# One-core hybrid transformer kernel: two heads in turns in the RWKV triangle products, convolution taps begun earlier, smaller reorderings

**Trace summary.** The page is one execution under the profiler, slowest core; times in us unless marked ns, Lnnn a source line. Parts: engine busy times, 40 slices in busy tenths (PEclk is TensorE's granted clock), DMA queues, the critical chain, the costliest instruction groups (busy, mean ns, idle before and its releaser), DMA issues. The chain is left out here.

```text
span 4094.1 us, 50797 instructions
## 1 busy us (share of the span) xinstructions
PE 3665.5 (90%) x21926; PEld 2344.3 (57%) x21926; DVE 1937.7 (47%) x2570; ACT 841.1 (21%) x1198; POOL 113.2 (3%) x96
## 2 busy tenths in 40 slices
PE   7999999899999999997969955699997739999996
PEld 3444478445777666766854423499996714444442
DVE  4334434424667777765444976655665360000001
ACT  2000000212444444432020124312211200000001
POOL 0000000000000000000000001100110000000000
PEclk9999999999999999998989976699998869999998
DMA  3011120210000000002030003410101417788785
GB/s 135 31 52 41 47 87 0 100 39 31 32 32 32 16 32 32 32 21 103 1 119 31 31 6 87 171 41 22 41 22 72 197 71 280 295 314 325 293 316 215
DMA packets 72916, 393.62 MB, mean 96 GB/s; under 512 B 5392, under 2 KB 35344, under 8 KB 54160
## 3 DMA queue, kind: packets, MB, share of 16 engines
q1 hardware_dynamic: 68112, 373.91, 23.5%
q0 software_dynamic: 4608, 16.78, 1.6%
HBM read 344.00 MB, written 46.66 MB: 95 GB/s over the span
## 5 line engine op out<-in xcount | busy, mean ns | idle before, releaser
L1212 PE MATMUL ps<-sb_ht,sb_ring 128*128 128x512 f32 x1024 | 444.5, 592 | 3.4 <-PEq L154 3.1
L2870 PE MATMUL ps<-sb_zt,sb_scr 128*128 128x512 f32 x1024 | 442.3, 592 | 1.1 <-ACT sb_scr L2934 1.1
L516 PE MATMUL ps<-sb_scr 128*128 128x256 f32 (+1 forms) x1248 | 408.6, 483 | 0.0
L2870 PEld LDWEIGHTS ps<-sb_zt,sb_scr 128*128 128x128 f32 x1024 | 194.5, 190 | 245.8 <-issue 244.4
L1212 PEld LDWEIGHTS ps<-sb_ht,sb_ring 128*128 128x128 f32 x1024 | 193.3, 190 | 241.6 <-issue 241.6
L516 PEld LDWEIGHTS ps<-sb_scr 128*128 128x128 f32 x1248 | 237.0, 190 | 162.2 <-issue 143.0
L516 PE MATMUL ps<-sb_ht,sb_scr 128*128 128x512 f32 (+1 forms) x736 | 273.6, 518 | 0.0
L516 PE MATMUL ps<-sb_ht,sb_ring 128*128 128x512 f32 x544 | 250.0, 605 | 16.6 <-PEq L154 16.6
L2870 PE MATMUL ps<-sb_ring,sb_scr 128*128 128x512 f32 x512 | 227.4, 597 | 9.8 <-DMA sb_ring<-in_expert_gate 7.4
L1315 PEld LDWEIGHTS ps<-sb_ring,sb_ht 128*128 128x128 f32 x2048 | 231.2, 192 | 7.7 <-issue 7.7
L2960 DVE TENSOR_SCALAR sb_scr<-ps,sb_par 128x1024 f32<-128x1024 f32 x16 | 20.5, 1284 | 450.6 <-PE ps L2870 450.6
(11 more groups left out here) (434 smaller groups left out, 5666.3 us busy)
## 6 DMA issues: line engine op xcount, KB each, us to landing
sb_ring<-in_expert_gate SPq DMA_DIRECT2D x32, 2048.0 KB, 14.4
sb_zt<-in_expert_up SPq DMA_DIRECT2D x32, 2048.0 KB, 18.1
sb_zt<-in_expert_down SPq DMA_DIRECT2D x32, 2048.0 KB, 7.5
sb_ring<-in_hgrn_heads SPq DMA_DIRECT2D x16, 1536.0 KB, 6.8
sb_ring<-in_pool_in SPq DMA_DIRECT2D x8, 2048.0 KB, 8.1
sb_zt<-rwkv_operands SPq DMA_DIRECT2D x16, 768.0 KB, 5.7
sb_ring<-in_mix_in SPq DMA_DIRECT2D x5, 2048.0 KB, 8.7
sb_scr<-in_x SPq DMA_DIRECT2D x16, 512.0 KB, 7.5
```

Of the source, the lines that this page charges most:

```text
L516: last = nc.tensor.matmul(out, lhsT=lhs[:, k, :], rhs=rhs[:, k, :], start=k == 0 and not add, stop=k == kt - 1, skip_group_check=add)
L1212: last = nc.tensor.matmul(M.ps[:, unit, half * 512:(half + 1) * 512], lhsT=w[:, k, cols], rhs=M.ht[:, k, half * 512:(half + 1) * 512], sta ...
L2870: last = nc.tensor.matmul(M.ps[:, unit, j * 512:(j + 1) * 512], lhsT=lhs[:, k, :], rhs=ww[:, k, :], start=k == 0, stop=k == KD - 1)
```

**Old kernel.**

| | before |
|---|---|
| median of 3 runs | 4101.25 us (4097.66 to 4103.22) |
| the profiled execution | 4095.84 us, span 4094.1 us |
| TensorE busy (matmul / weight load) | 90% / 57% |
| VectorE, ScalarE, GpSimd busy | 47%, 21%, 3% |
| mean granted TensorE clock | 0.942 of full speed |

**Reference program.**

```python
def conformer_conv(pc, conv_w, conv_b, ln_g, ln_b):
    val, gate = jnp.split(pc, 2, axis=-1)
    u = val * jax.nn.sigmoid(gate)
    u = lax.conv_general_dilated(          # 31 taps, one filter for each of 384 channels
        u, conv_w[:, None, :], (1,), padding=[(15, 15)],
        dimension_numbers=('NWC', 'WIO', 'NWC'), feature_group_count=CONV_WIDTH) + conv_b
    ...

def wkv7_scan(r, w, k, v, kk, a, reverse):     # 6 heads of 64, both directions
    def step(state, inp):
        r_t, w_t, k_t, v_t, kk_t, a_t = inp
        sa = jnp.einsum('bhij,bhj->bhi', state, -kk_t)
        state = (state * w_t[..., None, :]
                 + sa[..., :, None] * (kk_t * a_t)[..., None, :]
                 + v_t[..., :, None] * k_t[..., None, :])
        y_t = jnp.einsum('bhij,bhj->bhi', state, r_t)
        return state, y_t
    ...

def rwkv7_bidirectional(...):
    ...
    for d, (wd, ad) in enumerate(((wdf, adf), (wdb, adb))):
        ...
        ys = wkv7_scan(r_tm, tm(heads(w)), tm(k_d), v_tm, kk_tm, tm(heads(a)), reverse=(d == 1))
```

**Change tried.**

- Triangles: the four turns of (direction, parity) become two turns of direction. In each, the matmuls of the two parities (partitions 0 to 63 and 64 to 127) alternate, and write PSUM banks of their own. A turn has two parts: the products with operand 2 and one of the small triangles first, then the other small triangles and the products with operand 3. VectorE masks all from PSUM; ScalarE then packs 64x64 blocks from the masked tiles in SBUF, not from PSUM.
- The masks of the first pairs lose their sign, since what is packed is already signed.
- The joins read and write other PSUM addresses (P_AT, X_AT).
- Right side, solution and state sums: each matmul with 128 output partitions becomes two of 64; in the state sums the off-diagonal blocks are no longer computed.
- The state's scaling goes from VectorE to GpSimd.
- mixer_projections: the first eight blocks come in another order (a value and its gate together), so one tile of the convolution's input is ready after each of the pairs 0, 1, 2, and taps start in pair 1. Both first weight chunks are waited for at the start, and p1(4) is no longer issued a pair ahead.
- heads_prepare: TensorE's and ScalarE's order of work changes.
- out_projection with four chunks: the weight slots are released half way, after the fourth unit, not at the end.

```diff
                 if u + 1 < UNITS:
                     p2(u + 1)
-            pe.wait_ge(p3_mm, UNITS)
-            pe.sem_inc(W.used, chunks)
+                if chunks == 4 and u == TT // 2:
+                    pe.wait_ge(w_sums, 8)
+                    pe.wait_ge(p3_mm, TT // 2)
+                    pe.sem_inc(W.used, chunks)
+            if chunks == 2:
+                pe.wait_ge(p3_mm, UNITS)
+                pe.sem_inc(W.used, chunks)
...
     own = M.small[:, 32:32 + RT]
     PAIRS, RW0 = 10, 4
-    WHAT = ((("value", 2), ("gate", 0)), (("gate", 1), ("gate", 2)), (("value", 0), ("value", 1)),
-            (("query", 0), ("query", 1)))
+    WHAT = tuple((("value", j), ("gate", j)) for j in range(CT)) + ((("query", 0), ("query", 1)),)
+    PLACE = (((1, 2), (0, 1)), ((1, 3), (0, 2)), ((0, 0), (0, 3)), ((1, 0), (1, 1)))
 
     def blocks(q):
 
-        w = slot_view(M, (n0 + q // 2) % 2, KD, 512)
-        at = 2 * (q % 2 if q // 2 != 1 else 1 - q % 2)
-        a, b = (slice((at + j) * P, (at + j + 1) * P) for j in range(2))
-        return w[:, 0:4, a], w[:, 4:8, a], w[:, 0:4, b], w[:, 4:8, b]
+        if q < RW0:
+            (ca, a), (cb, b) = PLACE[q]
+        else:
+            ca = cb = q // 2
+            a, b = 2 * (q % 2), 2 * (q % 2) + 1
+        wa, wb = (slot_view(M, (n0 + x) % 2, KD, 512) for x in (ca, cb))
+        a, b = (slice(x * P, (x + 1) * P) for x in (a, b))
+        return wa[:, 0:4, a], wa[:, 4:8, a], wb[:, 0:4, b], wb[:, 4:8, b]
 
     def banks(q):
...
-                if q % 2 == 0:
+                if q == 0:
+                    W.wait(pe, n0 + 1)
+                if q == 0 or q >= RW0 and q % 2 == 0:
...
-                if q + 1 < PAIRS:
+                if q == RW0:
+                    p1(q)
+                if q + 1 < PAIRS and q + 1 != RW0:
                     p1(q + 1)
-                if q >= 2 and q % 2 == 0:
+                if q == RW0 - 1 or q >= RW0 and q % 2 == 0:
                     pe.wait_ge(p3_mm, q)
...
-                elif q == RW0 - 1:
-                    dve.wait_ge(first, RW0 - 1)
-                    dve.wait_ge(mixed, 5 * (RW0 - 1))
-                    dve.wait_ge(done, 2)
-                    for j in range(CT):
-                        mid = M.u[:, j, CPAD:CPAD + T]
-                        tt(mid, mid, val[:, j, :], ALU.mult).then_inc(glu, 1)
-                    dve.wait_ge(glu, CT)
-                ahead = (2, 2, 3, 2) if q >= RW0 else (2, 3, 4, 4) if q == RW0 - 1 else (0, 0, 0, 0)
+                elif 1 <= q < RW0:
+                    dve.wait_ge(first, q)
+                    dve.wait_ge(mixed, 5 * q)
+                    dve.wait_ge(done, q)
+                    mid = M.u[:, q - 1, CPAD:CPAD + T]
+                    tt(mid, mid, val[:, q - 1, :], ALU.mult).then_inc(glu, 1)
+                    dve.wait_ge(glu, q)
+                ready_tiles = min(q, CT)
+                ahead = (0, 0, 0, 0) if q == 0 else (3, 3, 4, 2) if q <= RW0 else (2, 2, 3, 1)
                 dve.wait_ge(kept, q + 1)
                 dve.wait_ge(p6_mm, q + 1)
                 tt(u2, u2, b, ALU.add).then_inc(mixed, 1)
-                some_taps(ahead[0])
+                some_taps(ahead[0], ready_tiles)
...
-            some_taps(len(todo))
+            some_taps(CT * CONV_K - sum(count))
...
             rank_up(1, 0)
+            pe.wait_ge(c_root, CT)
+            scores(0)
             rank_up(1, 1)
-            pe.wait_ge(c_root, CT)
...
+                k = 2 * n
+                if 0 <= k - 3 < TT:
+                    output(k - 3)
+                if 1 <= k < 7:
+                    store_item(k - 1)
+                if 0 <= k - 1 < TT:
+                    turn(k - 1)
+                if k + 1 < TT:
+                    scores(k + 1)
+                if k == TT:
+                    pe.wait_ge(ex, AH * TT)
+                    channel_sum([M.conv[:, a, :] for a in range(CT)]).then_inc(cn_mean, 1)
+                if 0 <= k - 2 < TT:
+                    output(k - 2)
+                if k + 1 < 7:
+                    store_item(k)
                 if n + 2 < 6:
                     pe.wait_ge(item_cp, min(2 * n + 1, 6))
                     rank_up(n + 2, 0)
+                if 0 <= k < TT:
+                    turn(k)
+                if k + 2 < TT:
+                    scores(k + 2)
+                if k == TT:
+                    pe.wait_ge(cn_sq, CT)
+                    pe.wait_ge(cn_cen, CT)
+                    channel_sum(cn_tiles).then_inc(cn_var, 1)
+                if n + 2 < 6:
                     rank_up(n + 2, 1)
-            output(TT - 1) if 2 * 6 - 1 - 3 < TT - 1 else None
             for p in range(CT):
                 pe.wait_ge(bo, 1 + p)
                 pe.wait_ge(aa, 6)
...
+            act.wait_ge(ssq, CT)
             for a in range(CT):
-                act.wait_ge(ssq, a + 1)
                 act_(sq[:, a, :], PS[:, 1 + a, :], ACT.Ln, bias=eps_k).then_inc(c_root, 1)
             for a in range(CT):
                 act.wait_ge(c_root, a + 1)
                 act_(sq[:, a, :], sq[:, a, :], ACT.Exp, scale=-0.5).then_inc(c_root, 1)
+            sigmoids(1)
             for n in range(6):
                 decays(n)
...
-                for g, (d, par) in enumerate(groups):
-                    o, base = 64 * par, 2048 * par
-                    if g < 2:
-                        if not first:
-
-                            if g == 0:
-                                pe.wait_ge(t_cp, s)
-                            else:
-                                pe.wait_ge(y_cp, s)
-                                pe.wait_ge(s_ad, s * 2)
-                    else:
-                        pe.wait_ge(a_cp, s * 4 + (g - 1))
-                        pe.wait_ge(k_cp, s * 4 + (g - 1))
-                        pe.wait_ge(raw, s * 4 + (g - 1))
+                for d in range(2):
+                    if d:
+                        pe.wait_ge(a_cp, s * 2 + 1)
+                    elif not first:
+                        pe.wait_ge(t_cp, s)
+                        pe.wait_ge(y_cp, s)
                     for p in range(CT):
-                        k, b, a = (inp[o:o + 64, d, p, w, :] for w in (0, 2, 3))
-                        kr = inp[o:o + 64, d, p, 0:2, :].rearrange("p w n -> p (w n)")
-                        nc.tensor.matmul(F[:, base + 256 * p:base + 256 * (p + 1)], lhsT=b, rhs=kr,
-                                         start=True, stop=True)
-                        at = base + 768 + 256 * p
-                        nc.tensor.matmul(F[:, at:at + 256], lhsT=a, rhs=kr, start=True, stop=True)
-                        at = base + 1536 + P * p
-                        last = nc.tensor.matmul(F[:, at:at + P], lhsT=k, rhs=b, start=True, stop=True)
+                        for par, o in enumerate(HALF):
+                            at = 2048 * par + 256 * p
+                            nc.tensor.matmul(F[:, at:at + 256], lhsT=inp[o, d, p, 2, :],
+                                             rhs=inp[o, d, p, 0:2, :].rearrange("p w n -> p (w n)"),
+                                             start=True, stop=True)
+                    for par, o in enumerate(HALF):
+                        at = 2048 * par + 768
+                        last = nc.tensor.matmul(F[:, at:at + P], lhsT=inp[o, d, 2, 0, :], rhs=inp[o, d, 2, 2, :],
+                                                start=True, stop=True)
                     last.then_inc(a_mm, 1)
-                pe.wait_ge(k_cp, s * 4 + 3)
-                pe.wait_ge(raw, s * 4 + 3)
+                    if d:
+                        pe.wait_ge(k_cp, s * 2 + 1)
+                    elif not first:
+                        pe.wait_ge(s_ad, s * 2)
+                    for p in range(2):
+                        for par, o in enumerate(HALF):
+                            at = 2048 * par + 1792 + P * p
+                            nc.tensor.matmul(F[:, at:at + P], lhsT=inp[o, d, p, 0, :], rhs=inp[o, d, p, 2, :],
+                                             start=True, stop=True)
+                    for p in range(CT):
+                        for par, o in enumerate(HALF):
+                            at = 2048 * par + 1024 + 256 * p
+                            last = nc.tensor.matmul(F[:, at:at + 256], lhsT=inp[o, d, p, 3, :],
+                                                    rhs=inp[o, d, p, 0:2, :].rearrange("p w n -> p (w n)"),
+                                                    start=True, stop=True)
+                    last.then_inc(k_mm, 1)
+                pe.wait_ge(a_cp, s * 2 + 2)
...
                     r = F[:, 2048 + 512 * d + P * p:2048 + 512 * d + P * (p + 1)]
-                    nc.tensor.matmul(r, lhsT=inp[:, d, p, 0, :], rhs=sm[:, 3 * d + p, :], start=True, stop=True)
-                    for q in HALF:
-                        last = nc.tensor.matmul(r[:, q], lhsT=KM[2 * d + (q is HALF[1])][:, p, 0:P], rhs=v[:, d, p, q],
```

(145 more changed lines are left out.)

20 lines of the change are left out of this document (5 added, 15 removed).

**Effect.** The edit saved 2.6% of the run time.

The changed kernel takes 3992.28 us (median of 4 runs, 3989.61 to 3994.09) against 4099.45 us (4096.66 to 4103.22): a ratio of 0.9737, 95% interval 0.9721 to 0.9754, 107 us less. The profiled execution has a span of 3991.3 us, 102.8 us less than before (the one profiled before was 3.6 us faster than its median, the one after 0.9 us slower).

| until | before, us | after, us | change since the line above |
|---|---|---|---|
| second weights of the HGRN gates | 813.09 | 807.45 | -5.6 |
| store of x_rows, just ahead of the projections | 2107.80 | 2096.31 | -5.9 |
| end of the projections | 2422.01 | 2386.66 | -23.9 |
| end of attention and operands | 2626.25 | 2565.37 | -25.5 |
| end of the RWKV steps | 3090.66 | 2977.89 | -51.9 |

The account below looks back on a forecast made before the run. TensorE bounds the RWKV steps, TensorE then VectorE the projections, a chain of waits attention and operands. Terms -56, -25 and -8 sum to -89, so 4012 us; with possible extra savings or losses weighed, it predicted 4008 us, range 3960 to 4050.

Parts of the forecast that it names:

- Triangles: RWKV steps: 256-column records cost 0.215 us, not 0.33, as alternating heads hide weight loads; 108 us instead of 164.3, 56 less.
- two heads at the same time: RWKV triangles: if heads in turns also run at the same time, up to 40 us more are saved.
- New waits of TensorE behind the triangles: RWKV steps: masks, ScalarE's packing and VectorE's last pair follow one another; about 2.5 us a step, 20 us in all.
- Splits: RWKV steps: two 64x64 records replace a full 0.19 us one in state sums; with the other splits, some 20 us saved.
- State scaling on GpSimd: RWKV steps: moving the state's scaling to GpSimd is off the path.
- Projections: Projections stage: all 93 taps fit between VectorE's additions, removing the tail after TensorE's work; net -25 us.
- Attention and operands: Attention and operands stage: a chain of waits, some shortened by the new order; -8 us, uncertain.
- Early release of the weight slots: Output projections: releasing weights earlier gives about nothing.

**Why the prediction came close in the sum and missed in several of its terms.**

The forecast was 4008 us (3960 to 4050); measured were 3992 us. The direction and the range were right. Its terms add up to -89 us, and the forecast itself is 93 us below the time before; measured were -107. That it came so near is partly luck: three terms were too small, one rested on a misread row, and in the RWKV steps two errors cancel: the triangles with their new waits gave 21 us for a forecast of 36, the splits 31 us for a forecast of 20.

**The main cause.** By the first transfer of each stage in the two profiled executions, which are 102.8 us apart, the RWKV steps became 52 us shorter, the stage of attention and scan operands 25.5, the projections 23.9, and the places where weights now come earlier 11.5; 10 us were lost behind them. In the RWKV steps TensorE runs two small matmuls at the same time where they use different 64 partitions, of the operands or of the outputs. With the splits of right side, solution and state sums undone (one matmul with 128 output partitions, not two of 64), the steps took 33.6 us more; with the splits kept but the two output halves not in turns, 30.1 us more. So the turns, and not the narrower shape, carry nearly all that the splits gave, almost three fifths of the stage's gain. The triangles gave 38.9 us, of which the joins behind them lost 17.5 again. With one head made to end before the other began, the steps took 68 us more, of which some 40 are the turns by an estimate, as that run adds waits too. The Trainium skill, "TensorEngine Tiling (Array Packing)", Key Properties, states that different tiles can execute weight loads and matmuls in parallel, and under Theoretical Speedup up to 2x for a dimension of 64. This case's trace agrees: 12 records of 64x256 took 1.40 us in turns, and six took the same 1.40 us when one head had to end before the other began.

**Triangles, forecast -56 us before waits: right in sign, wrong in reason, near by luck.** The forecast read 0.33 us for a record of 256 columns from busy time divided by count, and took the surplus over 0.21 us for weight loads that can't be hidden. The distance of starts in the trace before was already 0.215 us, so there was no surplus to hide. What fell was that time itself, to 0.117 us, as two heads ran at once. Priced by the distance of starts at full clock, the products of the eight steps cost 104 us before and 56 us after; the forecast had 164 and 108. Both ends were too high by about as much, and only their difference came out near. The forecast had named two heads at the same time as an extra of up to 40 us; it came in place of the gain from weight loads and not on top of it.

**New waits of TensorE behind the triangles, forecast +20 us: somewhat too small, and part of it is the clock.** Inside the triangles came waits of 0.68 and 0.60 us a step for VectorE's masks, 10 us in all. The stretch of the joins (the 64x64 products of the inverse) grew by 17.5 us in eight steps, and that is not all waiting (1.08 and 1.87 us a step for GpSimd, which needs the blocks that ScalarE packs; before, waits of 0.34, 1.18 and 0.57 us stood there). The granted clock now falls to half in the joins of every step, for 3.4 or 6.8 us, and before it did so in two steps of eight. Those two took 28.2 and 29.3 us for their joins and the five other later steps 26.9, so a fall costs 1.3 to 2.4 us. By that, an estimate, about 9 of the 17.5 us are the clock. The forecast had no term for it.

**Splits, forecast -20 us: mechanism missed, size too small.** Right side and its reach to the transposes went from 4.07 to 2.86 us, the solution from 2.72 to 1.45, the state sums from 2.88 to 1.50: 3.9 us a step, 30.9 us in all. The forecast priced a full record of the state sums at 0.19 us by busy time over count, where the starts are 0.11 us apart, and gave no reason why two narrow records should cost less than a full one. The reason is that the two run at the same time; the output products with 64 output partitions did so already in the kernel before (four records of 128 columns in 0.22 us, 0.055 each).

**State scaling on GpSimd, forecast off the path: agrees.** It runs while TensorE does the first triangle part, and TensorE's only wait ahead of the right side is one of 0.43 us for ScalarE, as before. No run undid it alone.

**Projections, forecast -25 us: right.** VectorE had 21 taps of the convolution (25.2 us) behind TensorE's last product. Now TensorE is as full as before in the long stretch, VectorE is busy 183 of 210 us in it instead of 156, none of the taps stand behind TensorE's last product, and the stage is 23.9 us shorter. No run undid the earlier taps alone, so this rests on the two traces.

**Attention and operands, forecast -8 us: far too small.** It gave 25.5 us; with the old order alone put back the kernel took 4019.5 us, 27 us more. TensorE was busy 116 of 204 us in that stage and is busy 115 of 179 us now: what was left to win were waits. The trace before named 48.8 us of TensorE's waits for two ScalarE products (the sigmoids and the item copies), which is where the forecast should have looked; 32.5 us of them went, some came back at other lines, and TensorE's idle time in the stage fell by 25 us. Which of the moved lines did most was not tried.

**Early release of the weight slots (given back half way through the output projections of the pooling and the HGRN layer, not at their end), forecast nothing: missed.** With the late release put back the kernel took 4003.1 us, 11 us more. The forecast gave no row for it. Before, TensorE was idle for 7.8 us between the norm's last transposes and the gates' first products, now for 2.0 us (7.2 with the late release). At the memory keys, behind the other projection of this kind, it was idle for 20.9 us, now for 14.4 (20.5 with the late release): the weights are issued 73 us ahead of the memory rows and not 4, and these rows land in 4.4 us and not in 10.9.

**What stays open.** The stretch from the norm ahead of the experts to the end took 876.4 us instead of 868.8 in the profiled executions. In the kernel with the splits undone it took 867.8 us, in five other variants 873 to 877 us. No edit touches it. The difference is spread over the experts, 43.9 us from one to the next before, 43.8 with the splits undone and 44.3 after; within 600 us of them TensorE waited 7.4, 6.2 and 10.5 us for the gate weights' transfer, which is a part of it. Why, no run shows. The stretch between the RWKV steps and that norm took 2.5 us more, also unexplained.

**What to carry to other kernels.**

Where a product uses half of the rows (K of 64) or half of the output partitions, order the program so that neighbours use opposite halves: here the time per record fell from 0.215 to 0.117 us. For the halves of the rows, runs of six records of each head did nearly as well (7 us more for the kernel); for the output halves, runs of twelve and more lost all of it. Price a record by the distance of starts in the timeline, not by a group's busy time over its count, once groups alternate. In a stage in which no engine is busy more than 70%, add up the waits of the engine that feeds the others (here 48.8 us at one line; reordering gave 25.5 us net). And where a change puts new waits before TensorE, look at the granted clock behind them: here it fell to half for 3.4 or 6.8 us in every step.

**What the runs showed of the hardware that was not expected.**

Two matmuls in turns on opposite halves cost the time of one. In turns, twelve records of 256 columns took the 1.40 us that six took alone.

Order alone doesn't keep two heads apart. With all of one head's products ahead of the other's in runs of six records, ten records of 256 columns still took 1.40 us (0.14 each), and two records of a later line started 0.11 us before the last two of an earlier one. Only in the run in which TensorE waited for its own last product did six records take the whole 1.40 us, 0.233 each. For the output halves order was enough: with one half's products of a direction ahead of the other's, in runs of twelve records, the solution took 2.1 us a step and not 1.45.

The granted clock is part of what the turns cost and gave. In the first step the triangles fell from 22.6 to 11.0 us, more than later (12.6 to 8.7). At the low clock the turns give the same factor as at full clock: twelve records took 2.72 us, 0.227 each, against 0.425 before. But before, the clock was at 0.50 for all 22.5 us of them, and now it was 0.74 on average over the 11.0 us, since it rose to full speed within them; with one head made to end before the other it was 0.50 for all 29 us. In the joins of each step the clock fell to half again; in one of them it fell at 2788.8 us, within the second of two waits (1.08 and 1.87 us) with 0.56 us of work between.

GpSimd took 0.82 us for a state scaling of 64x384 that took VectorE 0.55 us.

Transfers issued behind others land later: 1 MB of memory rows landed 10.6 us after their issue 4 us behind two weight transfers of 2 MB each, and after 4.4 us when those had gone out 73 us before.
